# One two-plane tile for the split weights of plain units, with even and odd rows at different remainders modulo 256

## The edit

The two `whi` and two `wlo` tiles are replaced by one tile `W4` of two planes: plane 0 holds the even rows, plane 1 the odd rows, and within a plane lie in turn the high rows of the two buffers and then their low rows. The tile starts at a multiple of 256 bytes, and a plane takes 8192 + 128 bytes, so that even rows start at remainder 0 and odd rows at remainder 128 modulo 256. Two paddings put `free` and `keep_ab` at remainder 128, and with them the bases of `AB`, `COB`, `YB` and `GOB`; `XB` already starts at 128 (the first free byte is 1121, which is rounded up to 1152). Before, `free` and the bases that follow from it were at remainder 0, and `whi` and `wlo` at 128. Copies and subtractions now write both planes in one instruction, through access patterns with one more dimension. Kept units (`KW`) use the same kind of pattern, on the memory that they had.

```diff
-        whi = [place(f"whi{s}", [KR, P], w, FR) for s in range(2)]
-        wlo = [place(f"wlo{s}", [KR, P], w, FR) for s in range(2)]
+        w[0] = (w[0] + 255) // 256 * 256
+        half = 4 * (KR // 2) * P
+        W4 = place("W4", [2, half + 32], w, FR)
+
+        def split_rows(n, r0, r1):
+
+            rows = W4[:, :, n * (KR // 2) * P:(n + 1) * (KR // 2) * P]
+            return rows.rearrange("p e (h n) -> p h e n", n=P)[:, r0:r1]
+
+        def split_row(n, r):
+
+            at0 = (n * (KR // 2) + r // 2) * P
+            return W4[:, r % 2, at0:at0 + P]
...
+        w[0] = (w[0] + 127) // 256 * 256 + 128
         free = w[0]
...
         WGK = place("WGK", [512], w)
+        w[0] = (w[0] + 127) // 256 * 256 + 128
         keep_ab = w[0]
...
+        def raw_rows(u, k):
+
+            return raw[u % 4][:, :, :].rearrange("p (h e) n -> p h e n", e=2)[:, 0:(k + 1) // 2]
+
+        def high_rows_of(u, k):
+
+            return kept_rows(u, 0)[:, 0:(k + 1) // 2] if kept(u) else split_rows(u % 2, 0, (k + 1) // 2)
...
+        def high_row(u, r):
+
+            return KW[:, u - end_unit - WHOLE, 0, r, :] if kept(u) else split_row(u % 2, r)
+
+        def low_row(u, r):
+
+            return KW[:, u - end_unit - WHOLE, 1, r, :] if kept(u) else split_row(2 + u % 2, r)
...
-                A(high_of(ps)[:, 0:k, :], raw[ps % 4][:, 0:k, :], ACT.Copy).then_inc(S["hi_ready"], 1)
+                A(high_rows_of(ps, k), raw_rows(ps, k), ACT.Copy).then_inc(S["hi_ready"], 1)
...
-                TT(low_of(u)[:, 0:k, :], raw[u % 4][:, 0:k, :],
-                   high_of(u)[:, 0:k, :].bitcast(F), ALU.subtract).then_inc(S["lo_ready"], 1)
+                TT(low_rows_of(u, k), raw_rows(u, k), high_rows_of(u, k).bitcast(F), ALU.subtract).then_inc(S["lo_ready"], 1)
...
-                hi, lo = high_of(ps)[:, r, :], low_of(ps)[:, r, :]
+                hi, lo = high_row(ps, r), low_row(ps, r)
```

More of the change, by code:

```diff
@@ L253, in kept, with kept_rows, low_rows_of @@
             return u >= end_unit + WHOLE
[L255 to L261, removed]
+        def kept_rows(u, which):
+            return KW[:, u - end_unit - WHOLE, which].rearrange("p (h e) n -> p h e n", e=2)
+        def raw_rows(u, k):
+            return raw[u % 4][:, :, :].rearrange("p (h e) n -> p h e n", e=2)[:, 0:(k + 1) // 2]
+        def high_rows_of(u, k):
+            return kept_rows(u, 0)[:, 0:(k + 1) // 2] if kept(u) else split_rows(u % 2, 0, (k + 1) // 2)
+        def low_rows_of(u, k):
+            return kept_rows(u, 1)[:, 0:(k + 1) // 2] if kept(u) else split_rows(2 + u % 2, 0, (k + 1) // 2)
+        def high_row(u, r):
+            return KW[:, u - end_unit - WHOLE, 0, r, :] if kept(u) else split_row(u % 2, r)
+        def low_row(u, r):
+            return KW[:, u - end_unit - WHOLE, 1, r, :] if kept(u) else split_row(2 + u % 2, r)
         PD = ctx.enter_context(nc.psum_tensor("PD", [P, 4, 512], F))
@@ L924, in first_w @@
                 act.wait_ge(raw_landed[u], 16)
-                A(whi[u][:, 0:KT, :], raw[u][:, 0:KT, :], ACT.Copy).then_inc(S["hi_ready"], 1)
+                A(high_rows_of(u, KT), raw_rows(u, KT), ACT.Copy).then_inc(S["hi_ready"], 1)
             def token_squares(c):
@@ L1499, in lo_ahead @@
                 hold("dve", S["hi_ready"], 4 * i + (u + 1))
-                TT(wlo[u % 2][:, 0:k, :], raw[u % 4][:, 0:k, :],
-                   whi[u % 2][:, 0:k, :].bitcast(F), ALU.subtract).then_inc(S["lo_ready"], 1)
+                TT(low_rows_of(u, k), raw_rows(u, k), high_rows_of(u, k).bitcast(F), ALU.subtract).then_inc(S["lo_ready"], 1)
             def run(name, evac):
@@ L2589, in half_unit @@
                 for r in range(KT):
-                    hi, lo = high_of(u)[:, r, :], low_of(u)[:, r, :]
+                    hi, lo = high_row(u, r), low_row(u, r)
                     mm(line_of(t), hi, AB[:, 0, r, t0:t1], start=r == 0, stop=False)
@@ L2679, in ffn @@
                     for n in range(2):
-                        mm(PM[:, n, 0:HT], whi[0][:, 0, :], XH[:, 0, 0:HT], start=True, stop=True)
+                        mm(PM[:, n, 0:HT], high_row(0, 0), XH[:, 0, 0:HT], start=True, stop=True)
                 for g, nf, ss in groups(f):
@@ L2748, in high_rows @@
                     for t0, t1 in ((0, FRONT), (FRONT, T)):
-                        mm(line(u)[:, t0:t1], whi[u][:, r, :], x[:, r, t0:t1], start=(r == 0 and x is XH), stop=False)
+                        mm(line(u)[:, t0:t1], high_row(u, r), x[:, r, t0:t1], start=(r == 0 and x is XH), stop=False)
             def low_rows(u, r0, r1):
@@ L2756, in low_rows @@
                     for t0, t1 in ((0, FRONT), (FRONT, T)):
-                        last = mm(line(u)[:, t0:t1], wlo[u][:, r, :], XH[:, r, t0:t1], start=False, stop=(r == KT - 1))
+                        last = mm(line(u)[:, t0:t1], low_row(u, r), XH[:, r, t0:t1], start=False, stop=(r == KT - 1))
                 if r1 == KT:
@@ L3157, in last_row @@
                     pe.wait_ge(S["last_read"], q - 1)
-                for p, (wt, x) in enumerate(((whi, COH), (whi, COL), (wlo, COH))):
+                for p, (wt, x) in enumerate(((high_row, COH), (high_row, COL), (low_row, COH))):
                     for e in range(2):
-                        last = mm(PM[:, 2 * (q % 2) + e, 0:HT], wt[ps % 2][:, q, :], x[:, KT - 1, e * HT:(e + 1) * HT],
+                        last = mm(PM[:, 2 * (q % 2) + e, 0:HT], wt(ps, q), x[:, KT - 1, e * HT:(e + 1) * HT],
                                   start=(p == 0), stop=(p == 2))
```

## The computation

```python
def swiglu(x, w_gu, w_down):
    gate, up = jnp.split(x @ w_gu, 2, axis=-1)
    return (jax.nn.silu(gate) * up) @ w_down

def trunk(x, ssm0, conv0, gla0, hgrn0, p):
    h = x
    for l in range(DEPTH):                       # DEPTH = 2, D_MODEL = 1024, D_FF = 2816
        h = h + 0.5 * swiglu(rms_norm(h, p['norm_ffn1'][l]), p['ffn1_w_gu'][l], p['ffn1_w_down'][l])
        u = rms_norm(h, p['norm_mix'][l])
        ...                                      # m = mixer_ab(u, ...) or mixer_c(u, ...): u @ w_in, a scan, @ w_out
        h = h + m
        h = h + 0.5 * swiglu(rms_norm(h, p['norm_ffn2'][l]), p['ffn2_w_gu'][l], p['ffn2_w_down'][l])
    return rms_norm(h, p['norm_final']), ...
```

## Baseline

| | |
|---|---|
| time, median of 3 runs (lowest to highest) | 2326.51 us (2326.07 to 2327.6) |
| span of the profiled execution | 2325.5 us (no other time is recorded for it) |
| TensorE matmul (PE) busy | 2294.0 us, 99%, 20579 matmuls |
| TensorE weight load (PEld) busy | 2266.2 us, 97% |
| VectorE (DVE) busy | 1720.5 us, 74% |
| ScalarE (ACT) busy | 1143.9 us, 49% |
| mean granted TensorE clock | 0.998 of full speed |
| chain of waits that ended last | PE 83%, DVE 7%, ACT 4%, DVEq 3% |

### One profiled run, no edit

The page is one execution under the profiler, slowest core; times in us unless marked ns, Lnnn a source line. Parts: engine busy times, 40 slices in busy tenths (PEclk is TensorE's granted clock), DMA queues, the critical chain, the costliest instruction groups (busy, mean ns, idle before and its releaser), DMA issues.

```text
span 2325.5 us, 49874 instructions
## 1 busy us (share of the span) xinstructions
PE 2294.0 (99%) x20579; PEld 2266.2 (97%) x20579; DVE 1720.5 (74%) x2587; ACT 1143.9 (49%) x1769; POOL 14.4 (1%) x50
## 2 busy tenths in 40 slices
PE   8999999999999999999999999999999999999998
PEld 8999999999999999999999999999999999999998
DVE  7767876788577567677867767876888867767885
ACT  6434444676354545343445434444677756424453
POOL 1000000000000000000000000000000000000000
PEclk9999999999999999999999999999999999999999
DMA  4323333332422223333323323332222223323331
GB/s 149 105 77 103 94 96 86 94 119 74 121 71 63 76 82 93 98 92 106 95 82 98 111 75 103 95 94 84 70 71 68 69 74 91 96 82 102 88 107 57
DMA packets 397773, 209.92 MB, mean 90 GB/s; under 512 B 11679, under 2 KB 393750, under 8 KB 397558
## 3 DMA queue, kind: packets, MB, share of 16 engines
q1 hardware_dynamic: 392166, 203.17, 30.7%
q10 hardware_dynamic: 5392, 3.72, 0.5%
HBM read 201.41 MB, written 5.45 MB: 89 GB/s over the span
## 4 chain that ended last, share of the span: by engine, by line
PE 83%; DVE 7%; ACT 4%; DVEq 3%; issue 1%; ACTq 1%; DMA 0%; SPq 0%
PE PD L2509 8%; PE PM L2619 8%; PE PM L2617 8%; PE PD L2514 8%; PE PM L2618 8%; PE PD L2515 8%; PE PD L2513 7%; PE PD L2510 7%; PE PD L2516 7%; PE PD L2619 3%; PE PD L2617 3%; PE PD L2618 3%; DVE wlo L1488 1%; DVE c_xl L2199 1%; DVE c_xl L2175 1%
## 5 line engine op out<-in xcount | busy, mean ns | idle before, releaser
L653 ACT ACTIVATE whi<-raw 128x1024 fp32r<-128x1024 f32 (+3 forms) x231 | 229.1, 992 | 356.7 <-PE PD L2516 350.8
L1488 DVE TENSOR_TENSOR wlo<-raw,whi 128x1024 fp32r<-128x1024 f32 (+3 forms) x233 | 267.3, 1147 | 69.3 <-ACT whi L653 47.9
L2509 PE MATMUL PD<-XB,whi 128*128 128x288 f32 x856 | 262.8, 307 | 2.2 <-DVE wlo L1488 2.0
L2514 PE MATMUL PD<-XB,whi 128*128 128x288 f32 x856 | 252.8, 295 | 0.0
L2515 PE MATMUL PD<-XB,wlo 128*128 128x288 f32 x856 | 252.0, 294 | 0.0
L2513 PE MATMUL PD<-XB,whi 128*128 128x256 f32 x856 | 241.9, 283 | 0.3 <-DVE XB L1526 0.3
L2510 PE MATMUL PD<-XB,whi 128*128 128x256 f32 x856 | 240.0, 280 | 0.0
L2516 PE MATMUL PD<-XB,wlo 128*128 128x256 f32 x856 | 238.3, 278 | 0.0
L2619 PE MATMUL PM<-XT,WL 128*128 128x272 f32 x720 | 208.3, 289 | 0.0
L2617 PE MATMUL PM<-XT,WH 128*128 128x272 f32 x720 | 207.6, 288 | 0.0
L2619 PE MATMUL PM<-XB,WL 128*128 128x272 f32 x720 | 207.6, 288 | 0.0
(11 more groups left out here) (519 smaller groups left out, 6683.7 us busy)
## 6 DMA issues: line engine op xcount, KB each, us to landing
raw<-in_ffn_w_down SPq DMA_DIRECT2D x64, 512.0 KB, 3.8
V<-in_ffn_w_gu SPq DMA_DIRECT2D x60, 512.0 KB, 3.9
V<-in_ffn_w_gu SPq DMA_DIRECT2D x120, 256.0 KB, 4.5
raw<-in_ab_w_in SPq DMA_DIRECT2D x44, 512.0 KB, 3.9
raw<-in_ffn_w_gu SPq DMA_DIRECT2D x32, 512.0 KB, 3.8
raw<-in_c_w_in SPq DMA_DIRECT2D x32, 512.0 KB, 4.0
raw<-in_ffn_w_down SPq DMA_DIRECT2D x32, 384.0 KB, 3.3
VF<-in_ffn_w_gu SPq DMA_DIRECT2D x12, 512.0 KB, 4.6
```

What stands on the lines that cost most here:

```text
L653: A(high_of(ps)[:, 0:k, :], raw[ps % 4][:, 0:k, :], ACT.Copy).then_inc(S["hi_ready"], 1)
L1488: TT(low_of(u)[:, 0:k, :], raw[u % 4][:, 0:k, :], high_of(u)[:, 0:k, :].bitcast(F), ALU.subtract).then_inc(S["lo_ready"], 1)
L2509: mm(front, hi, x[:, 0, r, 0:FRONT], start=first, stop=False)
L2514: mm(front, hi, x[:, 1, r, 0:FRONT], start=False, stop=False)
```

## Expected

The prediction took TensorE's matmul pace to bound the kernel. From 2326.5 us it took 10.7 for slow rows made fast and added 1 for writes in shorter pieces, near 2317 us, range 2309 to 2325.

## On the chip

The edit hardly moved the run time (+0.26%).

The kernel became slightly slower: 2332.49 us (median of 9 runs, 2330.27 to 2334.12) against 2326.07 us (9 runs, 2324.07 to 2327.64), a ratio of 1.0026 with a 95% interval of 1.0018 to 1.0035. The forecast was 2317 us, with 2309 to 2325 as the range.

A forecast was written before the change was run, and what follows sets the result against it.

The forecast's parts named there:

- TensorE bounds the kernel: Where the change acts, matmuls are busy 99% of the span without idle time in plain units, so only row pace moves the end.
- even and odd rows differ by about 0.0125 us: Plain rows: against AB even 0.74 us, odd 0.76; against XB even 0.76, odd 0.74; difference put at 0.0125 us.
- the short row is the one whose front: AB and XB rows: in both fast cases the front starts 128 bytes from the weights modulo 256, in slow ones at their remainder.
- a row's pace is set by this distance alone: Plain rows: the change gives every row the fast relation; half of 1707 are slow, 853 x 0.0125 = 10.7 us saved.
- products with WH and WL keep their time: Products with WH and WL keep their mix of relations; no time was entered for them in the sum.
- The microsecond left for writes in shorter pieces: Copies and subtractions of weights: about 1 us added for writing in shorter pieces.
- The way to the slower side: Rows are fast by sharing a remainder with weights loaded beside them; all turn slow, 10.7 us more, 2337 us; slower: 0.09.

## Afterwards

### Why the prediction was wrong

The main cause of the measured outcome: the kernel lost 6.4 us (2326.07 to 2332.49) by the pace of TensorE in two places, both through addresses alone. A plain row is the six matmuls of one block of weights, a product the twelve matmuls that go through the tiles WH and WL. The new bases of WH, WL and XT slowed the products by 6.1 ns each, 504 times, 3.1 us; and putting even and odd weight rows 128 bytes apart removed the faster of two patterns into which plain rows fall, 1.4 ns a row on average, 1707 times, 2.4 us. With the odd rows back at the remainder of the even ones, and nothing else changed, the kernel took 2327.88 us, a ratio of 1.0004 to before; with the bases alone moved, 2330.38 us, 1.0012. The remaining 0.9 us is not assigned; it is within the spread of the runs (3.6 us before, 3.9 after). The 2.4 us is counted against a trace of before in which 21% of the row pairs had the faster pattern; in two kernels whose plain rows lay where they lay before it was about half (means of 750.45 and 750.21 ns a row, against 752.14 before and 753.56 after), so the size of this part hangs on a share that was not controlled.

- That TensorE bounds the kernel, and that only the pace can move the end, held: matmuls are busy 99% of the span before and after, and the first matmuls of the rows with XB wait 2.2 us in all in both.
- That even and odd rows differ by about 0.0125 us, with opposite sign for the two x tiles, was read rightly from the timeline (746.8 and 759.1 ns with AB, 756.0 and 746.5 with XB, as means over the kernel before). That the short row is the one whose front, the first 288 columns of its x row, starts 128 bytes from its weights modulo 256 held too, as long as all weight rows had one remainder: with AB moved to the other remainder and the weights left alone, the odd rows with AB became the short ones (746.8 against 758.9).
- The step that failed was the next one: that a row's pace is set by this distance alone, so that giving every row the fast distance makes every row fast and saves 0.0125 us in each of 853 slow rows, 10.7 us. After the change all rows of AB and XB have that distance, and rows still alternate, 742 and 766 ns, even ones short in the AB stretches and odd ones short in an XB stretch. So a row's own distance does not set its time alone; what a layout has is the sum of a pair. That sum was 1507 ns after, just what the slower stretches took before.
- What the difference by parity hid was already in the trace of before: stretches with the same addresses ran at two paces, 24 rows with XB in 17.93 us in the second feed-forward stage and in 18.08 us in the third. The gain on offer was the difference between these stretches (1493 and 1507 ns a pair), and not that between even and odd rows. With the odd weight rows moved to the remainder of the even ones, and everything else as in the changed kernel, 359 of 1386 pairs took 1493 ns again and the ratio to before fell from 1.0026 to 1.0004; with alternating remainders 15 did.
- The relation does count among alternating rows, but on average with the other sign than forecast: with the weights tile 128 bytes lower, so that the front shares the remainder of its weights, the mean plain row took 751.6 ns against 753.6. One stretch of 24 rows took 18.00 us where the changed kernel took 18.08, though another of 40 rows took 30.26 where it took 30.14.
- That products with WH and WL keep their time, because they keep their mix of relations, failed too; it was a term put at nothing, and it was 3.1 us. The padding that the change brings moved the tiles WH, WL and XT by 128 bytes modulo 256. With the bases alone moved in this way, 42 products took 63.52 us as in the changed kernel; with the weights tile changed alone they took 63.26, as before (63.25). Moving WH and WL alone, or XT alone, gave 63.35 and 63.32, so it seems to take both, though no run moved these and nothing else.
- The microsecond left for writes in shorter pieces was not needed: copies went from 992 to 995 ns, subtractions from 1147 to 1151, and neither is waited for more.
- The way to the slower side was named (all rows at the slow pace, 2337 us), but as a loss in plain rows alone, and with a size taken from the parity difference again. Its pace did not come: the mean plain row took 753.6 ns, not the 759.1 of the long rows before.

The Trainium skill ("SBUF — State Buffer", section "A bandwidth-pool intuition that's wrong (but worth ruling out)") lists a second, independent read port for weight loads beside the one of the moving operand. Whoever takes from this that the place of the weights cannot change the pace finds otherwise here: moving the odd weight rows alone by 128 bytes changed 24 rows from 18.08 to 17.92 us, and the measurement decides. The Trainium skill ("TensorE: Matmul & The Clock Gate", section "Back-to-back issue gap") says that in a stream of pairs of weight load and matmul the spacing is set by both. The trace agrees with it in so far as the place of the weights shows in the spacing. By the gap that the same section of the Trainium skill gives for an isolated matmul, a plain row would take 695 ns, an estimate; it took 747 to 757.

What stays open: by what the weights and the moving tiles get in each other's way, and what decides which of its patterns a stretch enters. Waits end differently in each kernel, and a stretch without a wait kept its pattern with few exceptions (in each trace at most 4 of the 21 to 24 stretches with 20 or more undisturbed row pairs showed a second one), which fits an entry set by how the stretch begins; no run tried that.

### What to carry to other kernels

Where a timeline shows even and odd steps of different length, judge the layout by the sum over a long stretch, and first compare long stretches of the kernel that have the same addresses: if these run at two paces, the step's own operands do not set it. A change of the layout of one tile that shifts the base of others is two changes: time them apart, since here the shift of bases alone gave a ratio of 1.0012 and the layout alone 1.0008, of the 1.0026 of both. Effects of 1 to 6 ns on a row or product are read well from 40 steps of a timeline, where single runs of the whole kernel differ by several microseconds; but several stretches are needed, as one may hold a pace that the next does not.

### What the runs showed of the hardware

The pace of a steady stream of weight loads and matmuls at full granted clock depends on where the operands lie, here at remainders 0 or 128 modulo 256 (no other was tried), and falls into one of a few paces: for the same six matmuls of a row 746.7, 750.0, 753.3 and 756.5 ns (17.92, 18.00 and 18.08 us for 24 rows, 30.26 us for 40). The same addresses can hold two of them, 746.7 and 753.3 with all weight rows at one remainder, 750.0 and 756.5 with alternating rows whose front shares the remainder of its weights. A long stretch nearly always keeps the one that it began with: of the stretches with 20 or more undisturbed row pairs, at most 4 of 21 to 24 in a trace showed a second. And one moved tile changes the time of matmuls that do not read it: when XT alone was moved (with small tiles behind it), the second product, which reads XB, went from 1512.3 to 1516.9 ns.
